# RWKV stages of a two-block network on one core: a chunk's tokens stand in the partition half of the head's parity

### What does this kernel compute?

```
# 8 heads of 64 features, 256 tokens, one state S of 64x64 per head
def step(S, inp):
    r_t, w_t, k_t, v_t, kk_t, b_t = inp
    sa = einsum('bhvk,bhk->bhv', S, kk_t)
    S = S * w_t - sa (x) b_t + v_t (x) k_t
    return S, einsum('bhvk,bhk->bhv', S, r_t)
y = scan(step, 0, ...)
y = (head_standardize(y) * gn_w + gn_b + bonus) * g
u = sigmoid(g_a) * (y @ br_a) + sigmoid(g_b) * (y_b @ br_b)
```

### What was edited?

The token-major arrays get another layout. Before, a chunk's 64 tokens stood in the partition half of the chunk's parity; now they stand in the half f of the head's parity, and the place along the free axis is u = 4c + h // 2. Hence every small matmul reads both operands from half f and writes to half f, and neighbouring matmuls alternate f.

- The four turned arrays are made by matmuls of 64x64 pieces against the identity, in place of 128x128 transposes; so is the last turn of Y.
- L2110's product (Qtt with XT) now writes XQ in the new layout, and ScalarE copies it.
- In the recurrence, RK with Vt and R with S and RB with SA are summed in one bank (two banks in turn, by chunk); Y is one copy of 128x256; SA is one operation; the products that don't need the state (`unmoved`) are issued one chunk ahead; `beside` stands at two places of a chunk, one call each; two semaphores are new (moved, stepped).

```
-def unit(c, h):
-    return (h % 2) * NH + (c // 2) * 4 + h // 2
 def units(fn):
     for c in range(NCH):
         for h in range(NH):
-            o, f = (c % 2) * CH, (h % 2) * CH
-            last = fn(c, c // 2, slice(o, o + CH), h, slice(f, f + CH), h // 2)
+            f = slice((h % 2) * CH, (h % 2) * CH + CH)
+            last = fn(4 * c + h // 2, f, c, h // 2)
+def place(K, bank, u, f):
+    return K.PS[f, bank + u // NH, (u % NH) * CH:(u % NH + 1) * CH]
...
-                for i in range(TT):
-                    for c in range(4):
-                        m = pe.transpose(K.PS[:, 2 * n + i, c * P:(c + 1) * P], a[:, c, i * P:(i + 1) * P], K.ident)
+                m = units(lambda u, f, c, p: pe.matmul(place(K, 2 * n, u, f), a[f, p, c * CH:(c + 1) * CH], K.ident[f, f],
+                                                       start=u % NH == 0, stop=u % NH == NH - 1, skip_group_check=True))
...
+            unmoved(0)
             for c in range(NCH):
+                at = slice(c * CH, (c + 1) * CH)
                 if c > 0:
-                    pe.wait_ge(K.dve.h, K.dve.at(3 * c))
+                    pe.wait_ge(K.moved.h, K.moved.at(c))
+                    K.mark(heads(... XQ[f, 4 * c + p, :], S[f, p, :] ...), K.pe2)
+                    heads(... K.PS[f, Y_BANKS[c % 2], to], R[f, p, at], S[f, p, :] ...)
+                    beside(2 * c - 1)
+                pe.wait_ge(K.dve.h, K.dve.at(c + 1))
+                if c < NCH - 1:
+                    K.mark(heads(... Btt[f, 4 * c + p, :], SA[f, 4 * c + p, :] ...), K.pe)
+                K.mark(heads(... RB[f, 4 * c + p, :], SA[f, 4 * c + p, :] ...), K.stepped)
+                if c < NCH - 1:
+                    if c >= 1:
+                        pe.wait_ge(K.kept.h, K.kept.at(c))
+                    unmoved(c + 1)
                 beside(2 * c)
-                beside(2 * c + 1)
+            beside(KC - 1)
```

More of the change, by code:

```diff
@@ L1997, in _ @@
             for n, (a, b) in enumerate(((Bt, Q), (Kt, Q), (Kt, R), (Bt, R))):
-                m = units(lambda c, i, o, h, f, p: pe.matmul(
-                    K.PS[o, 2 * n + h % 2, (unit(c, h) % NH) * CH:(unit(c, h) % NH + 1) * CH], a[f, p, c * CH:(c + 1) * CH],
-                    b[f, p, c * CH:(c + 1) * CH], start=unit(c, h) % NH == 0, stop=c >= 2 and p == 3, skip_group_check=True))
+                m = units(lambda u, f, c, p: pe.matmul(place(K, 2 * n, u, f), a[f, p, c * CH:(c + 1) * CH], b[f, p, c * CH:(c + 1) * CH],
+                                                       start=u % NH == 0, stop=u % NH == NH - 1, skip_group_check=True))
                 K.mark(m, K.pe)
@@ L2086, in product, with products @@
             def product(bank, a, b, g):
[L2087 to L2092, removed]
-                return m
+                for u in range(g * NH, (g + 1) * NH):
+                    for f in (slice(0, CH), slice(CH, P)):
+                        m = pe.matmul(place(K, bank, u, f), a[f, u, :], b[f, u, :], start=u % NH == 0, stop=u % NH == NH - 1,
+                                      skip_group_check=True)
+                return m
+            def products(bank, a, b):
+                product(bank, a, b, 0)
+                return product(bank, a, b, 1)
             pe.wait_ge(K.dve.h, K.dve.at(1))
@@ L2096, in _ @@
                 K.mark(product(0, off, X, g), K.pe)
-            K.mark(paired_units(lambda c, i, o, h, f, p: pe.matmul(
-                K.PS[o, 6 + i, h * CH:(h + 1) * CH], MT[o, unit(c, h), :], Vt[o, i, h * CH:(h + 1) * CH],
-                start=h == 0, stop=h == NH - 1, skip_group_check=True)), K.pe2)
+            K.mark(products(6, MT, Vt), K.pe2)
             for b in range(1, LEVELS):
@@ L2130, in recurrence_stage, with heads, chunk @@
     early = [c for c in range(KC) if c not in late]
[L2132 to L2137, removed]
+    Y_BANKS, S_BANKS = (3, 5), (1, 2)
+    def heads(fn):
+        for p in range(4):
+            for f in (slice(0, CH), slice(CH, P)):
+                m = fn(p, f, slice(p * CH, (p + 1) * CH))
+        return m
+    def chunk(a, c):
+        return a[:, 4 * c:4 * c + 4, :]
     with nc.Block() as block:
@@ L2164, in gate, with unmoved @@
                 K.mark(m, K.late if j < 3 else K.used)
+            def unmoved(c):
+                heads(lambda p, f, to: pe.matmul(K.PS[f, Y_BANKS[c % 2], to], RK[f, 4 * c + p, :], Vt[f, 4 * c + p, :],
+                                                 start=p == 0, stop=False, skip_group_check=True))
+                if c < NCH - 1:
+                    heads(lambda p, f, to: pe.matmul(K.PS[f, S_BANKS[c % 2], to], Ktt[f, 4 * c + p, :], Vt[f, 4 * c + p, :],
+                                                     start=p == 0, stop=False, skip_group_check=True))
@@ new lines, in _ @@
+                if c < NCH - 1:
+                    K.mark(heads(lambda p, f, to: pe.matmul(K.PS[f, S_BANKS[c % 2], to], Btt[f, 4 * c + p, :], SA[f, 4 * c + p, :],
+                                                            start=False, stop=p == 3, skip_group_check=True)), K.pe)
+                K.mark(heads(lambda p, f, to: pe.matmul(K.PS[f, Y_BANKS[c % 2], to], RB[f, 4 * c + p, :], SA[f, 4 * c + p, :],
+                                                        start=False, stop=p == 3, skip_group_check=True)), K.stepped)
@@ L2194, in _ @@
             pe.wait_ge(K.normed.h, K.normed.at(2))
-            for c in range(4):
-                for i in range(TT):
-                    m = pe.transpose(K.PS[:, 3 + c // 2, (c % 2) * SEQ + i * P:(c % 2) * SEQ + (i + 1) * P], Y[:, i, c * P:(c + 1) * P], K.ident)
+            for c in range(NCH):
+                m = heads(lambda p, f, to: pe.matmul(K.PS[f, 3 + p // 2, (p % 2) * SEQ + c * CH:(p % 2) * SEQ + (c + 1) * CH], Y[f, 4 * c + p, :],
+                                                     K.ident[f, f], start=c == 0 and p % 2 == 0, stop=c == NCH - 1 and p % 2 == 1,
+                                                     skip_group_check=True))
             K.mark(m, K.hturned)
@@ L2201, in _ @@
             gate(3)
[L2202 removed]
+            pe.wait_ge(K.kept.h, K.kept.at(NCH + 1))
             K.arrived(pe, BRANCH)
@@ L2249, in _ @@
             for c in range(NCH):
-                i, o = c // 2, half(c)
                 if c == 0:
-                    K.mark(v.tensor_scalar(SA[o, i, :], U[o, i, :], -1.0, None, ALU.mult), K.dve)
+                    K.mark(v.tensor_scalar(chunk(SA, c), chunk(U, c), -1.0, None, ALU.mult), K.dve)
                 else:
[L2254 to L2262, removed]
@@ L2266, in _ @@
+                    new = K.PS[:, S_BANKS[c % 2], 0:4 * CH].rearrange("p (a v) -> p a v", a=4)
                     if c > 0:
                         st(v.tensor_tensor(S, S, new, ALU.add))
[L2268 to L2275, removed]
-                            st.go(m)
```

69 lines of the change are left out of this document (29 added, 40 removed).

### What does the profiler show before the change?

How to read it: one execution, slowest core, us unless ns; L and a number is a source line. 1 busy time by engine, 2 the same in 40 slices (tenths; PEclk the granted TensorE clock), 3 DMA queues, 4 the chain that set the end, 5 groups by cost and what they waited for, 6 DMA issues and landing times. The chain is left out here.

```text
span 3053.0 us, 36610 instructions
## 1 busy us (share of the span) xinstructions
PE 2807.5 (92%) x16110; PEld 1963.3 (64%) x16110; DVE 766.8 (25%) x1540; ACT 418.5 (14%) x853; POOL 0.2 (0%) x4
## 2 busy tenths in 40 slices
PE   7989899888888988878999998999999999989998
PEld 3655434333557332323888888888888888788887
DVE  2141212111432101101211456421121133644112
ACT  1032211110112110100100311110010031111000
POOL 0000000000000000000000000000000000000000
PEclk9999999999999999999999999999999999999999
DMA  9411899999853999999344432134434343303340
GB/s 388 169 56 58 369 428 427 428 427 428 362 212 125 402 428 428 426 428 427 142 162 171 162 117 85 70 101 162 154 135 165 145 182 114 135 3 112 137 165 27
DMA packets 59383, 691.52 MB, mean 227 GB/s; under 512 B 10384, under 2 KB 13072, under 8 KB 14448
## 3 DMA queue, kind: packets, MB, share of 16 engines
q1 hardware_dynamic: 55408, 685.59, 55.7%
q10 hardware_dynamic: 3840, 3.93, 0.4%
HBM read 688.45 MB, written 1.05 MB: 226 GB/s over the span
## 5 line engine op out<-in xcount | busy, mean ns | idle before, releaser
L1335 PE MATMUL banks<-main,weight_ring 128*128 128x256 f32 x2560 | 559.4, 379 | 6.6 <-DVE main L1430 6.6
L1335 PEld LDWEIGHTS banks<-main,weight_ring 128*128 128x128 f32 x2560 | 486.5, 190 | 73.6 <-issue 8.1
L1042 PE MATMUL banks<-weight_ring,main 128*64 128x512 f32 (+1 forms) x1520 | 465.3, 605 | 22.6 <-DMA weight_ring<-in_up 18.4
L1346 PE MATMUL banks<-main,weight_ring 128*128 128x256 f32 x1408 | 310.4, 379 | 0.0
L1346 PEld LDWEIGHTS banks<-main,weight_ring 128*128 128x128 f32 x1408 | 267.8, 190 | 36.1
L1539 PE MATMUL banks<-main,weight_ring 128*128 128x256 f32 x1248 | 275.8, 381 | 0.0
L1539 PEld LDWEIGHTS banks<-main,weight_ring 128*128 128x128 f32 x1248 | 237.1, 191 | 36.0 <-issue 4.5
L1068 PE MATMUL banks<-weight_ring,main 128*32 128x512 f32 (+1 forms) x752 | 237.0, 617 | 22.3 <-issue 22.3
L1042 PEld LDWEIGHTS banks<-weight_ring,main 128*64 128x64 f32 (+1 forms) x1520 | 133.6, 125 | 170.8 <-issue 170.1
L1426 DVE TENSOR_TENSOR main<-banks,tmp 128x256 f32<-128x256 f32 x88 | 37.3, 424 | 697.8 <-PE banks L1335 695.8
L1158 DVE TENSOR_TENSOR main<-banks,main 64x512 f32<-64x512 f32 (+1 forms) x64 | 44.3, 692 | 504.8 <-ACT main L1130 504.8
(11 more groups left out here) (392 smaller groups left out, 2788.4 us busy)
## 6 DMA issues: line engine op xcount, KB each, us to landing
weight_ring<-in_up SPq DMA_DIRECT2D x60, 2048.0 KB, 30.9
weight_ring<-in_down SPq DMA_DIRECT2D x45, 2048.0 KB, 28.8
weight_ring<-in_f_in SPq DMA_DIRECT2D x44, 2048.0 KB, 8.1
weight_ring<-in_gate SPq DMA_DIRECT2D x35, 2048.0 KB, 25.8
weight_ring<-in_mix_in SPq DMA_DIRECT2D x24, 2048.0 KB, 8.3
weight_ring<-in_ada_w SPq DMA_DIRECT2D x22, 2048.0 KB, 18.6
weight_ring<-in_f_out SPq DMA_DIRECT2D x44, 1024.0 KB, 4.8
constants<-in_gate SPq DMA_DIRECT2D x15, 2048.0 KB, 26.8
```

Of the source, the lines that this page charges most:

```text
L1042: m = pe.matmul(K.PS[64 * j:64 * j + S * CAP, hf, :], x, w[j][:, k, :], start=k == 0, stop=k == KC - 1, tile_position=(0, 64 * j))
L1335: m = pe.matmul(K.PS[:, 4 + c, g * SEQ:(g + 1) * SEQ], w[:, k, g, c * P:(c + 1) * P], H[:, k, :], start=g + k == 0, stop=g == 1 and k == K ...
L1346: m = pe.matmul(K.PS[:, o // 2, (o % 2) * SEQ:(o % 2 + 1) * SEQ], w[:, c, o * P:(o + 1) * P], hid[:, b, c, :], start=first and c == 0 and ...
```

### How long did it take before?

| | us |
|---|---|
| median of three runs | 3056.26 |
| lowest and highest of them | 3054.81, 3062.36 |
| the profiled execution's own time | 3054.75 |
| span of its trace | 3053.0 |
| TensorE busy in the span | 2807.5 |
| VectorE busy | 766.8 |
| ScalarE busy | 418.5 |

### Did it help?

The kernel needs nearly the same time, 0.21% more.

The change took 3061.88 us (median of 20 runs, 3055.19 to 3066.99), the kernel before 3054.58 (20 runs, 3049.12 to 3062.36). The ratio is 1.0021, 95% interval 1.0014 to 1.0029: slower by 4 to 9 us, less than 0.3%; the medians differ by 7.3. The profiled execution took 3061.20 us, 6.45 more than that of before.

What follows compares the result with a forecast made beforehand. TensorE, busy 92% of the span, was taken as the bound. Terms of 5.7 + 6.7 + 1.8 - 5.8 + 2.6 = +11.0 us, less 3.4 for the clock, gave +7.6 and a forecast of 3063 us, range 3056 to 3070.

Steps and rivals of the forecast that it cites:

- The spacing: All small matmuls of the three stages: two diagonal tiles in turn, 29.3 ns per record at full clock.
- rival 3: New small products: one bank serialises both row halves, 58 in place of 29.3 ns, +55 us on top, 3121; chance 0.02.
- rival 4: Small products: no loss of tiles, pairs overlap at 15 ns as in L2110, 27 us less, 3038; chance 0.03.
- Turns: Matrices stage: 32 transposes become 128 matmuls against the identity, 256 records in 7.69 us, +4.0 us a layer.
- Inverse: Inverse stage: L2110's product loses its four tiles, +0.9 us a layer; XQ's copies on ScalarE cost nothing.
- Recurrence: Recurrence: 320 records take 9.38 us at the diagonal spacing, less added switches, net -2.9 us a layer at full clock.
- The switch: Recurrence: going to the 128x128 form and back costs 0.30 us; seven such places of four, +0.9 us a layer.
- Waits: Recurrence: new waits for SA, the state and the copy of Y are covered; a lost cover costs its full length.
- Clock: Recurrence's start: the fall stays but 3.4 us of half clock less, worth 1.7 us a layer, -3.4 in all.
- rival 2: Recurrence's start: no fall of the clock at all, -6.8 us, so +4.2 in all, 3059; chance 0.16.
- The sum: All stages, both layers: +11.0 us at the clock as it fell, -3.4 for the clock, +7.6 us in all.

Runs made afterwards that it cites:

- e12: Old layout with the inverse's first three VectorE operations moved early, plus the first beside opening the recurrence ahead of chunk 0's products: 3041.47 us, ratio 0.9953 to before.
- e2: The change with both calls of beside at one place of a chunk, and state-free products ahead of the wait for SA: 3057.31 us.
- e7: The kernel before, with the matrices stage's 128 products walked over the two diagonal tiles first, then the other two: 3054.79 us.
- e11: The kernel before, with the inverse's first three VectorE operations moved into the end of the matrices stage: 3044.01 us, ratio 0.9967.
- e3: The change with chunk 0's 32 matmuls that open the recurrence ordered by partition half, in runs of eight records: 3066.94 us.
- e6: The change with the inverse's first three VectorE operations moved into the end of the matrices stage: 3054.15 us, 1.000 of before.
- e4: The change with the copy of XQ back on VectorE, as one operation in front of the copy of U: 3066.04 us, one run.
- e10: The change with the recurrence opened by the state-free products of chunks 0 and 1, all 32 of one half, then all of the other: 3073.47 us.
- e9: The change with early inverse operations, beside at one place, and U copied in halves by VectorE and ScalarE: 3050.71 us, ratio 0.9986 to before.

### Why was the prediction right?

- **The spacing.** 29.3 ns was read from L2091 and L2114 and held in every new place: 29.2 in the turns, (2.08 - 0.22)/63 = 29.5 in the turn of Y. So the matrices stage came out within 0.15 us of the sum in both layers. That both row halves write into one bank cost nothing, as those two rows said; rival 3 is out, and so is rival 4.
- **Turns.** Two records each and no fewer: +4.0 forecast, 7.66 - 3.71 measured. An undoing of the turns alone wasn't tried, since the new layout has no use for what a 128x128 transpose gives.
- **Inverse.** +0.9 forecast, +0.6 and +0.8 found; layer 1 had 3.1 in place of 5.0 us of half clock. At its place the loss is as forecast: from the start of L2110's product to the recurrence 5.84 us in place of 4.81 in layer 1, of which the stop behind the stage is 0.1. So the first part of the inverse got shorter; for layer 2, whose half clock lasts as long as before, the reason wasn't traced.
- **Recurrence.** At equal clock the change takes 25.45 and before 31.38 - 3.4 = 27.97: -2.5, forecast -2.9. The kernel of e12, in the old layout without half clock, takes 28.3 with one switch more, which fits the 27.97. The switch is right (e2: 1.0 for three). The rest is that the first records behind a switch come more slowly: 0.52 us from L2168's first to L2170's first, 16 records, where 0.47 was reckoned; seven such places make 0.35 us.
- **Waits.** None of the new ones showed in the change; each cover held. In e2 the last chunk has no cover, and SA is late there by 0.2 us.
- **Clock.** The forecast was 3.4 us of half clock in place of 6.8; the profile has 0 and 3.4, so rival 2 in layer 1 and the forecast in layer 2. The prediction read the return after 3.3 us from the inverse of layer 2 alone; that of layer 1 in the same trace, with the same pairs, had 5.0 us of work at half clock. Over all profiles the recurrence's opening had, in layer 1 and layer 2: with products in one half 6.8 and 6.8 us (before), 6.8 and 3.4 (e7), 6.8 and 6.8 (e11); with pairs 0 and 3.4 (change), 3.4 and 3.4 (e2), 0 and 3.4 (e3), 0 and 3.4 (e6), 0 and 0 (e4); with long runs in one half 10.2 twice (e10); with 128x128 matmuls first none (e12); with pairs behind a stop of 1.1 us none (e9). That the opening decides was an assumption in the forecast. It is shown now by e10 and e12, whose openings alone were changed and which differ in both layers from the kernels that they start from. Why it is 0 in one layer or execution and 3.4 in another stays open.
- **The sum.** The stages give +5.9 us, the forecast's sum +7.6: the clock gave back 1.7 more than reckoned, the inverse cost 0.4 and the matrices stage 0.2 less, the recurrence at equal clock gained 0.7 less. The medians differ by 7.3; that this lies nearer to 7.6 than the stages do is luck.

### What carries over to other kernels?

A layout that puts every small product on two of four tiles is priced by records and spacing: count the records (a float32 transpose one, a matmul two) and take the spacing from a row with the same walk. A stop at a stage's border can weigh more than the spacing of the products: moving three VectorE operations across a barrier gave 10.6 us in the old layout (3054.58 to 3044.01), 10.2 of it in the stages, where the new layout's faster recurrence gave 2.5 us a layer at equal clock. Look at what TensorE did just before and just after each 0.50 in the clock rows, and try opening a stage behind a stop with 128x128 matmuls, as e12 did.

### What was not expected?

In these traces TensorE doesn't keep to the program's order between tiles. In e3_apart a record of L2168 starts at 1928.29, ahead of L2165's last ones at 1928.35 and after. The trace of before has it too: in chunk 1 of the recurrence L2180's first record starts at 1928.36 and that of L2178, which stands ahead of it in the program, at 1928.47. The Trainium skill, "TensorE: Matmul & The Clock Gate", "Part 3: Packing small matmuls — row/col tiling", says that matmuls start and end in program order; these rows show another order of starts, and the measurement decides. It is why an order by halves costs less than the count of tiles says, as long as the runs are short: 0.6 us for runs of eight records (e3), and the price reckoned plus a long half clock for runs of 32 (e10).

The half clock grew to 10 us when the opening got longer in one half (e10), so most of the loss was the clock: of the 6.3 us in layer 1, 1.6 were reckoned for the spacing.
